# Holding back the fourth and fifth x tile until three quarters of w_kv are in, and multiplying the first two token tiles together

## The chip, the cores and the metric

The kernel is one program for all 8 NeuronCores of one Trainium2 chip. The cores do not talk to each other: core c works on prompt sequence c // 2 (half of its 16 token tiles of 128 rows are the core's own, but keys and values are made for all 16) and on sequence c of the decode batch. The metric is the device time of the slowest core in microseconds (us). In what follows PE is TensorE, DVE is VectorE, ACT is ScalarE, POOL is GpSimd and SP is SyncE, which here does nothing but start transfers and wait.

## What is computed

One layer of a hybrid decoder: y = x + mix @ w_out. The front of the layer, the only part that the change touches, is

```
xn = rmsnorm(x, norm_in)                        # per token, over 2048 features
p  = xn @ w_in                                  # 7760 columns: q, k, v, gates, indexer, convolution
k  = partial_rope(rmsnorm(p["k"], g_k), pos)    # 2 key heads of 128
v  = p["v"]                                     # 2 x 128
ki = partial_rope(rmsnorm(p["k_idx"], g_kidx))  # 64, the indexer's key
wi = p["w_idx"] * scale                         # 16 head weights of the indexer
```

After it come queries and indexer queries, a top-256 selection by indexer score for each query, attention over the selected keys, a short gated convolution, and the output projection. Keys, values and indexer keys are results too.

## The kernel before, in words

The program is five instruction streams, one for each engine, written out by hand and tied together by semaphores; each engine works strictly in the order in which its stream is written. There is no scheduler. The first stage, the one at stake, makes k, v, k_idx and w_idx for 17 token tiles (16 of the prompt, and a last one with the decode tokens). Its weights `w_kv` are 592 columns by 2048 features, read as float32 and cast to bf16 on the way by four transfers on POOL's queue (line 669), one for each quarter of the features, each with a semaphore `d_wkv[j]`. The token tiles of x (128 x 2048 float32, 1 MB each) come on SP's queue (`load_x`, line 587) into five buffers `xst`. Ahead of tiles 3 and 4 SP waits for a count on `s_xs` (lines 595 and 597), which DVE raises when it has normalized tile 0 and tile 1. Behind them on SP's queue stand three small constants and x tiles 5, 6, 7, which wait for the buffers of tiles 0, 1, 2.

A tile goes through these steps, here called by the names in the code:

- ACT `x_square` (L1670, L1672): sum of squares and root of tile t.
- DVE `x_scale` (L1232, L1235): normalizes it to bf16 into `xsb`; raises `s_xs`.
- PE `x_transposes` (L859): sixteen 128 x 128 transposes into two PSUM banks.
- `x_evict`: ACT (L1678) copies the first eight transposes out of PSUM and raises `s_pevA`, DVE (L1242) copies the other eight and raises `s_pevD`.
- PE `kv_mm` (L878, L879): for each of 16 feature blocks a pair of matmuls, 512 and 80 columns wide, into two PSUM banks (banks 0 and 1 for even tiles, 2 and 3 for odd ones); raises `s_kmm`. For tile 0 it waits for each quarter of `w_kv` as it comes to it (lines 876 and 877).
- ACT `kv_evict` (L1690 to L1706): squares for the key norms and copies of v out of PSUM. DVE `kv_norm` (L1255 to L1278) and POOL (L710 to L723) finish the keys; SP stores own tiles (L612, L615, L618).
- PE `kv_transposes` (L888) and ACT `kv_evict_T` (L1712) put the keys into their transposed store.

Two orders matter. ACT's stream opens with `x_square(0)`, `x_square(1)`, `x_evict(0)`, `x_square(2)`, `x_evict(1)`, and then goes for n = 0, 1, ...: `kv_evict(n)`, `x_evict(n + 2)`, the transposed keys of n - 2, and the squares of one or two tiles further on (tile 3 at n = 0, tile 4 at n = 1). DVE's stream has the same shape: `x_scale(2)` stands ahead of `x_evict(1)`. PE's stream is: transposes of tiles 0 and 1, `kv_mm(0)`, transposes of 2, `kv_mm(1)`, transposes of 3, `kv_mm(2)`, and so on. At tile 4 POOL starts the load of the first quarter of the query weights (`load_q(0)`, line 692). After the stage PE goes on to the query projection (L902) and the rest.

Of the kernel before, what the change touches and what calls it, by code (L numbers as in the profile page):

```python
# [39 lines left out]
def build_program():  # L40
# [114 lines left out]
    Wkv = sb([128, 16, 592], BF16)  # L155
# [130 lines left out]
    ps = [psum[:, 512 * i:512 * (i + 1)] for i in range(8)]  # L286
# [76 lines left out]
    def xn_dst(tt):  # L363
        if tt == 16:
            return xnT_own, 1024
        if tt % 2 == 0:
            return xnT_own, (tt // 2) * 128
        return xnT_oth[(tt // 2) % 2], 0
# [167 lines left out]
    with ExitStack() as es:  # L536
        def sem(name):
# [5 lines left out]
        s_fz, s_gb, s_gc = sem("s_fz"), sem("s_gb"), sem("s_gc")  # L543

        d_x = [sem("d_x%d" % j) for j in range(NX)]
        s_sqx, s_sdx, s_rcx, s_xs, s_ptr, s_pevA, s_pevD = [
            sem("s_" + n) for n in ("sqx", "sdx", "rcx", "xs", "ptr", "pevA", "pevD")]

        d_wkv = [sem("d_wkv%d" % j) for j in range(4)]
        d_ko = [sem("d_ko%d" % j) for j in range(NJ)]  # L550
        s_kmm, s_ksq, s_ksd, s_kv, s_kd, s_kst, s_kr, s_kg, s_kb, s_kxt, s_kte = [
            sem("s_" + n) for n in ("kmm", "ksq", "ksd", "kv", "kd", "kst", "kr", "kg", "kb", "kxt", "kte")]
# [29 lines left out]
        @block.sync  # L582
        def _(sp):
            def load_x(tt):
                if tt >= NX:
                    sp.wait_ge(s_xs, tt - NX + 1)
                sp.dma_start(out=xst[tt % NX], in_=tile_rows(tt)).then_inc(d_x[tt % NX], 16)

            load_x(0)
            sp.dma_start(out=grow[0:1, :], in_=norm_in.rearrange("(o c) -> o c", o=1)).then_inc(d_gin, 16)  # L590
            load_x(1)
            sp.dma_start(out=CONST[:, 0:N_ROT], in_=consts[:, 0:N_ROT]).then_inc(d_c, 16)
            load_x(2)

            sp.wait_ge(s_xs, 1)
            load_x(3)
            sp.wait_ge(s_xs, 2)
            load_x(4)
            sp.dma_start(out=CONST[:, N_ROT:], in_=consts[:, N_ROT:]).then_inc(d_cm, 16)
            sp.dma_start(out=ptb, in_=ptab).then_inc(d_ptb, 16)  # L600
            sp.dma_start(out=cm4[0:4, :], in_=cm4_d).then_inc(d_cm4, 16)
            for tt in range(5, 8):
                load_x(tt)
            for n in range(17):
                if n + 8 < 17:
                    load_x(n + 8)
                if own(n):
                    js = n % NJ
                    rows = slice(n * 64, n * 64 + 128)
                    sp.wait_ge(s_kv, n + 1)  # L610
                    dst, src = (v_s, tq[js][0:4, 256:512]) if n == 16 else (v_own[rows, :], tq[js][:, 256:512])
                    sp.dma_start(out=dst, in_=src).then_inc(d_ko[js], 16)  # L612
                    sp.wait_ge(s_kr, n + 1)
                    dst, src = (k_s, tq[js][0:4, 0:256]) if n == 16 else (k_own[rows, :], tq[js][:, 0:256])
                    sp.dma_start(out=dst, in_=src).then_inc(d_ko[js], 16)  # L615
                    sp.wait_ge(s_kb, n + 1)
                    dst, src = (ki_s, tki[js][0:4, :]) if n == 16 else (ki_own[rows, :], tki[js])
                    sp.dma_start(out=dst, in_=src).then_inc(d_ko[js], 16)  # L618

            sp.wait_ge(s_wt, 1)  # L620
            for h in range(4):
                for q in range(4):
                    sp.dma_start(out=WR[32 * h:32 * h + 32, q, :], in_=W2[32 * q:32 * q + 32, h, :]).then_inc(d_wr, 16)
            sp.wait_ge(s_qte, 10)
            sp.dma_start(out=T64[0:64], in_=QIT_s[64:128, :, 0:4]).then_inc(d_q64, 16)
            sp.dma_start(out=T64[64:128], in_=QIT_s[0:64, :, 0:4]).then_inc(d_q64, 16)
            sp.wait_ge(s_Fo, 8)
            sp.dma_start(out=conv_p, in_=CO).then_inc(d_cvo, 16)
            sp.dma_start(out=conv_s, in_=COs).then_inc(d_cvo, 16)


            sp.wait_ge(s_nb, 7)

            def load_xr(j):
                c, p = osteps[j]
                a = j % 4
                if j >= 4:
                    sp.wait_ge(s_oy, j - 3)
                if p < 8:
                    i = TORD[p]  # L640
                    sp.dma_start(out=xr[a], in_=xall[2 * i * 128:(2 * i + 1) * 128, c * 512:(c + 1) * 512]).then_inc(d_xr[a], 16)
                else:
                    sp.dma_start(out=xr[a][:, 0:16].rearrange("p (b t) -> p b t", b=4), in_=x_sT[:, 4 * c:4 * c + 4, :]).then_inc(d_xr[a], 16)

            load_xr(0)
            load_xr(1)
            load_xr(2)
            for j, (c, p) in enumerate(osteps):
                if j + 3 < len(osteps):
                    load_xr(j + 3)  # L650
                a = j % 4
                sp.wait_ge(s_oy, j + 1)
                if p < 8:
                    i = TORD[p]
                    sp.dma_start(out=y_own[i * 128:(i + 1) * 128, c * 512:(c + 1) * 512], in_=yst[a]).then_inc(d_yo[a], 16)
                else:
                    sp.dma_start(out=y_s[:, 4 * c:4 * c + 4, :], in_=yst[a][:, 0:16].rearrange("p (b t) -> p b t", b=4)).then_inc(d_yo[a], 16)

            sp.wait_ge(d_ko[0], 16 * stores_to(16))
            sp.wait_ge(d_ko[2], 16 * stores_to(14))  # L660
            sp.wait_ge(d_cvo, 32)
            for a in range(4):
                sp.wait_ge(d_yo[a], 16 * len(range(a, len(osteps), 4)))
# [184 lines left out]
        def _(pe):  # L848
            def x_transposes(tt):
                pe.wait_ge(s_xs, tt + 1)  # L850
                for half in range(2):
                    if tt >= 1:
                        if half == 0:
                            pe.wait_ge(s_pevA, tt)
                        else:
                            pe.wait_ge(s_pevD, tt)
                    for j in range(8):
                        kt = half * 8 + j
                        ins = pe.transpose(out=psb[6 + half][:, j * 128:(j + 1) * 128],  # L859
                                           in_=xsb[tt % 2][:, kt * 128:(kt + 1) * 128], identity=ident_b)  # L860
                    ins.then_inc(s_ptr, 1)

            def kv_mm(n):
                src, t0 = xn_dst(n)
                bk = 2 * (n % 2)
                pe.wait_ge(s_pevA, n + 1)
                pe.wait_ge(s_pevD, n + 1)
                if n < 2:

                    pe.wait_ge(s_gc, 4)  # L870
                if n >= 2:

                    pe.wait_ge(s_kv, n - 1)
                    pe.wait_ge(s_kst, n - 1)
                for kt in range(16):
                    if n == 0 and kt % 4 == 0:
                        pe.wait_ge(d_wkv[kt // 4], 16)
                    pe.matmul(ps[bk], lhsT=src[:, kt, t0:t0 + 128], rhs=Wkv[:, kt, 0:512], start=kt == 0, stop=kt == 15)  # L878
                    ins = pe.matmul(ps[bk + 1][:, 0:80], lhsT=src[:, kt, t0:t0 + 128], rhs=Wkv[:, kt, 512:592],  # L879
                                    start=kt == 0, stop=kt == 15)  # L880
                ins.then_inc(s_kmm, 1)

            def kv_transposes(n):
                pe.wait_ge(s_kb, n + 1)
                if n >= 2:
                    pe.wait_ge(s_kte, n - 1)
                for j in range(4):
                    ins = pe.transpose(out=psb[4 + n % 2][:, j * 128:(j + 1) * 128], in_=kb[n % NJ][:, j * 128:(j + 1) * 128],  # L888
                                       identity=ident_b)
                ins.then_inc(s_kxt, 1)  # L890
# [271 lines left out]
            pe.wait_ge(s_pc, NPC)  # L1162
            x_transposes(0)
            x_transposes(1)
            for n in range(17):
                kv_mm(n)
                if n + 2 < 17:
                    x_transposes(n + 2)
                if n >= 2:
                    kv_transposes(n - 2)  # L1170
            for m in range(NQ):
                q_mm(m)
                if m < 2:
# [28 lines left out]
            for j, (c, p) in enumerate(osteps):  # L1202
# [9 lines left out]
                if p < 8:  # L1212
                    i = TORD[p]
                    for ft in range(16):
                        ins = pe.matmul(ps[OBANK[j % 4]], lhsT=(MIXA if ft < 8 else MIXC)[:, ft % 8, i * 128:(i + 1) * 128],  # L1215
                                        rhs=WO[c][:, ft, :], start=ft == 0, stop=ft == 15)
                else:

                    for b in range(4):
                        for ft in range(16):  # L1220
                            ins = pe.matmul(ps[OBANK[j % 4]][:, 4 * b:4 * b + 4], lhsT=WO[c][:, ft, b * 128:(b + 1) * 128],
                                            rhs=MIX_s[:, ft, 0:4], start=ft == 0, stop=ft == 15)
# [787 lines left out]
```

## Time and profile before

| | us |
|---|---|
| median of 3 timed runs | 968.73 |
| lowest, highest | 968.28, 1004.63 |
| profiled execution, slowest core (core 2), first to last instruction | 967.0 |
| the same, fastest core (core 7) | 958.8 |
| PE busy on the slowest core | 872.9 (90%) |
| DVE, ACT, POOL busy | 531.6, 507.7, 161.0 |

For the profiled execution there is the span of its cores; what lies around the span is the 1.3 to 1.7 us by which the lowest and the median run stand above it. PE is the busiest engine, but busy shares are averages: in the first 100 us PE waits often, for x, for weights and for ACT, while from about 100 us on it hardly waits. A row of the timeline gives the start in us, the length in us, engine, line, operation, output <- input, the count of instructions merged into it, and in brackets how long the engine had been idle and what ended that.

### The profile page before, as it was taken

Reading aid. Unit: us, or ns where it says so; the run is one execution under the profiler, and the core shown is the slowest. Engines: PE = TensorE matmul, PEld = TensorE weight load, DVE = VectorE, ACT = ScalarE, POOL = GpSimd, SP = SyncE. Lnnn points to the kernel's source line nnn. Section 1 sums busy time; section 2 is a strip of 40 time slices with the busy share of each in tenths; the row PEclk is TensorE's granted clock in tenths of the full one; section 3 lists DMA queues with packets and bytes.
Section 4 is the critical chain, followed back from the end, with each engine's and each line's share of the span. In section 5 each row is a group of like instructions: output and inputs, shape, how many; then the busy total and the mean of one; then the engine's idle time right before and its main releaser. Section 6 shows DMA issues by size and latency. Waiting matters only on the chain.

```text
span 967.0 us, 19246 instructions; the slowest of 8 cores (958.8 to 967.0 us)
## 1 busy us (share of the span) xinstructions
PE 872.9 (90%) x6811; PEld 496.6 (51%) x6878; DVE 531.6 (55%) x1379; ACT 507.7 (53%) x926; POOL 161.0 (17%) x273
## 2 busy tenths in 40 slices
PE   5589899999999999999999999977778886799998
PEld 2356554455557667666754445533333444444444
DVE  3388842268854433445433768998395979212121
ACT  2487942245558997210047664468989885500000
POOL 2046540012112111122000000013111111110000
PEclk9799999999999999999999999999999998899999
DMA  9979439964126879599642222040000006596544
GB/s 203 287 218 200 145 58 145 162 99 79 24 36 119 142 121 161 105 162 163 111 84 49 44 45 44 2 88 1 1 1 2 1 1 98 120 175 174 148 137 111
DMA packets 28734, 98.31 MB, mean 102 GB/s; under 512 B 7257, under 2 KB 9313, under 8 KB 22881
## 3 DMA queue, kind: packets, MB, share of 16 engines
q0 software_dynamic: 9792, 59.05, 36.9%
q1 hardware_dynamic: 18850, 38.02, 13.4%
q8 instruction: 59, 0.97, 0.4%
q14 instruction: 33, 0.27, 0.1%
HBM read 145.22 MB, written 10.81 MB: 161 GB/s over the span
## 4 chain that ended last, share of the span: by engine, by line
PE 71%; ACT 12%; DMA 7%; DVE 5%; issue 3%; POOL 1%; SPq 0%; ACTq 0%; DVEq 0%; POOLq 0%
PE psum L1043 28%; PE psum L1215 11%; PE psum L902 11%; ACT t L1808 3%; DMA t<-w_kv 3%; ACT t L1810 3%; PE psum L952 3%; DVE t L1487 3%; PE psum L878 3%; PE psum L967 2%; DMA t<-xall 2%; PE psum L969 2%; PE psum L931 2%; DMA t<-t 1%; PE psum L1114 1%
## 5 line engine op out<-in xcount | busy, mean ns | idle before, releaser
L1043 PE MATMUL psum<-t,t 128*128 128x384 bf16 (+1 forms) x1920 | 303.9, 312 | 0.0
L1043 PEld LDWEIGHTS psum<-t,t 128*128 128x128 bf16 x1920 | 180.5, 98 | 101.6 <-issue 17.4
L1808 ACT ACTIVATE t<-psum 128x1024 bf16<-128x1024 f32 x140 | 140.8, 1026 | 46.3 <-PE psum L952 33.4
L1487 DVE TENSOR_SCALAR_CACHE_REDUCE t<-t,t 128x512 bf16<-128x512 f32 (+6 forms) x98 | 151.4, 1545 | 2.9
L902 PE MATMUL psum<-t,t 128*128 128x512 bf16 x560 | 127.7, 379 | 0.8
L1215 PE MATMUL psum<-t,t 128*128 128x512 bf16 x500 | 110.4, 379 | 0.7
L1810 ACT ACTIVATE t<-psum 128x1024 bf16<-128x1024 f32 x72 | 73.5, 1023 | 31.5 <-PE psum L969 31.4
L967 PE MATMUL psum<-t,t 128*128 128x512 bf16 x144 | 56.4, 392 | 34.7 <-DVE t L1503 13.8
L1657 DVE TENSOR_TENSOR t<-psum,t 128x512 f32<-128x512 f32 (+1 forms) x36 | 22.8, 635 | 113.6 <-PE psum L1215 102.5
L902 PEld LDWEIGHTS psum<-t,t 128*128 128x128 bf16 x576 | 54.5, 98 | 59.7
L1215 PEld LDWEIGHTS psum<-t,t 128*128 128x128 bf16 x512 | 49.8, 98 | 59.0
L878 PE MATMUL psum<-t,t 128*128 128x512 bf16 x255 | 72.0, 396 | 7.9 <-DMA t<-w_kv 7.9
L1849 ACT ACTIVATE t<-psum 128x384 f32<-128x384 f32 (+1 forms) x48 | 23.1, 481 | 97.4 <-PE psum L1043 97.3
L952 PE MATMUL psum<-t,t 64*128 64x512 bf16 (+1 forms) x304 | 54.6, 372 | 15.9 <-ACT t L1810 11.9
L879 PE MATMUL psum<-t,t 128*128 128x80 bf16 x272 | 55.4, 204 | 1.2 <-issue 0.4
L878 PEld LDWEIGHTS psum<-t,t 128*128 128x128 bf16 x272 | 27.6, 102 | 41.4 <-issue 13.4
L969 PE MATMUL psum<-t,t 128*128 128x512 bf16 x122 | 47.7, 391 | 0.0
L1006 PE MATMUL psum<-t,t 128*128 128x129 bf16 x576 | 45.9, 224 | 0.3 <-ACT t L1810 0.3
L1006 PEld LDWEIGHTS psum<-t,t 128*128 128x128 bf16 x576 | 38.5, 100 | 14.5 <-issue 5.4
L952 PEld LDWEIGHTS psum<-t,t 64*128 64x128 bf16 x304 | 14.3, 93 | 54.5 <-issue 52.1
L1670 ACT ACTIVATE t<-t 128x2048 bf16<-128x2048 f32 x17 | 32.4, 1907 | 17.6 <-DMA t<-xall 17.5
L967 PEld LDWEIGHTS psum<-t,t 128*128 128x128 bf16 x144 | 14.2, 99 | 51.4 <-issue 42.7
(211 smaller groups left out, 1158.5 us busy)
## 6 DMA issues: line engine op xcount, KB each, us to landing
t<-w_f POOLq DMA_DIRECT2D x20, 1024.0 KB, 11.1
t<-xall SPq DMA_DIRECT2D x17, 1024.0 KB, 16.9
t<-w_q POOLq DMA_DIRECT2D x4, 2048.0 KB, 17.9
t<-w_out POOLq DMA_DIRECT2D x4, 2048.0 KB, 18.4
t<-xall SPq DMA_DIRECT2D x32, 256.0 KB, 5.3
y_own<-t SPq DMA_DIRECT2D x32, 256.0 KB, 3.7
t<-w_kv POOLq DMA_DIRECT2D x4, 592.0 KB, 23.0
v_own<-t SPq DMA_DIRECT2D x8, 128.0 KB, 4.8
```

What stands on the lines that cost most here:

```text
L878: pe.matmul(ps[bk], lhsT=src[:, kt, t0:t0 + 128], rhs=Wkv[:, kt, 0:512], start=kt == 0, stop=kt == 15)
L879: ins = pe.matmul(ps[bk + 1][:, 0:80], lhsT=src[:, kt, t0:t0 + 128], rhs=Wkv[:, kt, 512:592], start=kt == 0, stop=kt == 15)
L902: ins = pe.matmul(ps[QBANK[m % 4]], lhsT=xnT_own[:, kt, i * 128:(i + 1) * 128], rhs=(WqB if b_ % 2 else WqA)[:, kt, :], start=kt == 0, sto ...
L952: ins = pe.matmul(dst[:, 512 * e + x * ncol:512 * e + (x + 1) * ncol], lhsT=QIT[64 * e:64 * e + 64, a, TORD[p], q, :], rhs=KIT[64 * e:64 * ...
L967: pe.matmul(half.rearrange("p (h t) -> p h t", h=4), lhsT=KT[:, gg, s_ * 128:(s_ + 1) * 128], rhs=QT[:, 4 * gg:4 * gg + 4, t * 128:(t + 1) ...
L969: ins = pe.matmul(half, lhsT=mask[:, s_ * 128:(s_ + 1) * 128], rhs=ID4, start=False, stop=True)
L1006: ins = pe.matmul(OUT[:, h // 2, h % 2, :], lhsT=PT[ORD[i] % 3][:, 512 * e + 128 * h:512 * e + 128 * (h + 1)], rhs=Vb[:, s_, gg, :], start ...
L1043: ins = pe.matmul(ps[bk][:, 0:nn], lhsT=Wf[l % NF][:, kt, sub * 128:(sub + 1) * 128], rhs=xnT_own[:, kt, c0:c0 + nn], start=kt == 0, stop= ...
L1215: ins = pe.matmul(ps[OBANK[j % 4]], lhsT=(MIXA if ft < 8 else MIXC)[:, ft % 8, i * 128:(i + 1) * 128], rhs=WO[c][:, ft, :], start=ft == 0, ...
L1487: chain(v.tensor_scalar(out=jb[:, 0:nk], in0=IS[p][:, 0:nk], scalar1=bis[:, 6:7], scalar2=None, op0=ALU.is_ge, op1=ALU.add, accum_out=bis[ ...
L1808: ac.activation(out=Rh[ORD[i] % 5], in_=PP[i % 2], func=AF.Relu)._wait_ge(s_qk, ORD[i] + 1).then_inc(s_rl, 1)
L1810: ac.activation(out=PT[ORD[i] % 3], in_=PP[i % 2], func=AF.Exp, scale=SCALE)._wait_ge(s_s, ORD[i] + 1).then_inc(s_ex, 1)
```

## The change

On SP's queue the two waits for `s_xs` ahead of x tiles 3 and 4 go; one wait for `d_wkv[2]`, the third quarter of `w_kv`, takes their place ahead of tile 3. On PE a new function `kv_mm_first` replaces `kv_mm(0)` and `kv_mm(1)`: it waits for both tiles' evictions at its head, and then takes the quarters of `w_kv` in turn, four pairs of matmuls of tile 0 and four of tile 1 for each. The transposes of tiles 2 and 3 both come behind it. From tile 2 on everything stands as it was, and ACT, DVE and POOL run the same streams.

```diff
@@ -592,9 +592,8 @@
             load_x(2)
 
-            sp.wait_ge(s_xs, 1)
+            sp.wait_ge(d_wkv[2], 16)
             load_x(3)
-            sp.wait_ge(s_xs, 2)
             load_x(4)
             sp.dma_start(out=CONST[:, N_ROT:], in_=consts[:, N_ROT:]).then_inc(d_cm, 16)
...
+            def kv_mm_first():
+                for n in range(2):
+                    pe.wait_ge(s_pevA, n + 1)
+                    pe.wait_ge(s_pevD, n + 1)
+                pe.wait_ge(s_gc, 4)
+                for j in range(4):
+                    pe.wait_ge(d_wkv[j], 16)
+                    for n in range(2):
+                        src, t0 = xn_dst(n)
+                        for kt in range(4 * j, 4 * j + 4):
+                            pe.matmul(ps[2 * n], lhsT=src[:, kt, t0:t0 + 128], rhs=Wkv[:, kt, 0:512], start=kt == 0, stop=kt == 15)
+                            ins = pe.matmul(ps[2 * n + 1][:, 0:80], lhsT=src[:, kt, t0:t0 + 128], rhs=Wkv[:, kt, 512:592],
+                                            start=kt == 0, stop=kt == 15)
+                        if j == 3:
+                            ins.then_inc(s_kmm, 1)
+
             def kv_mm(n):
...
-                if n < 2:
-
-                    pe.wait_ge(s_gc, 4)
-                if n >= 2:
-
-                    pe.wait_ge(s_kv, n - 1)
-                    pe.wait_ge(s_kst, n - 1)
+                pe.wait_ge(s_kv, n - 1)
+                pe.wait_ge(s_kst, n - 1)
                 for kt in range(16):
-                    if n == 0 and kt % 4 == 0:
-                        pe.wait_ge(d_wkv[kt // 4], 16)
...
             x_transposes(0)
             x_transposes(1)
-            for n in range(17):
+            kv_mm_first()
+            x_transposes(2)
+            x_transposes(3)
+            for n in range(2, 17):
                 kv_mm(n)
                 if n + 2 < 17:
                     x_transposes(n + 2)
-                if n >= 2:
-                    kv_transposes(n - 2)
+                kv_transposes(n - 2)
```

PE, from the first matmul with `w_kv` (in these rows t_72 is `w_kv`, t_77 the transposed tile 0 and t_78 the transposed tile 1; t_44 is the identity, t_85 and t_86 are the two normalized tiles to transpose). Before:

```order
L878 MATMUL psum<-t_72,t_77 128x512 [waits s_pevA,s_pevD,s_gc,d_wkv0]
...
L878 MATMUL psum<-t_72,t_77 128x512 [waits d_wkv3]
...
L859 MATMUL psum<-t_44,t_85 128x128 [waits s_xs,s_pevA]
...
L878 MATMUL psum<-t_72,t_78 128x512 [waits s_pevA,s_pevD,s_gc]
```

And with the change (the new lines 872 and 873 are the pair in `kv_mm_first`, 886 the one in `kv_mm`, 858 the transposes):

```order
L872 MATMUL psum<-t_72,t_77 128x512 [waits s_pevA,s_pevD,s_gc,d_wkv0]
...
L872 MATMUL psum<-t_72,t_78 128x512
...
L872 MATMUL psum<-t_72,t_77 128x512 [waits d_wkv3]
...
L858 MATMUL psum<-t_44,t_85 128x128 [waits s_xs,s_pevA]
...
L858 MATMUL psum<-t_44,t_86 128x128 [waits s_xs,s_pevA]
...
L886 MATMUL psum<-t_72,t_77 128x512 [waits s_pevA,s_pevD,s_kv,s_kst]
```

The matmuls of tile 1 stand between the quarters of tile 0, and the wait at the head, which was for the evictions of tile 0 alone, is now for those of tile 1 as well.

SP, from x tile 2 (t_82) to x tile 6 (t_81). Before:

```order
L587 DMA t_82<-xall 128x2048
L587 DMA t_83<-xall 128x2048 [waits s_xs]
L587 DMA t_84<-xall 128x2048 [waits s_xs]
L599 DMA t_47<-consts 128x566
L600 DMA t_162<-ptab 128x1
L601 DMA t_157<-cm 4x4
L587 DMA t_80<-xall 128x2048 [waits s_xs]
L587 DMA t_81<-xall 128x2048 [waits s_xs]
```

And with the change:

```order
L587 DMA t_82<-xall 128x2048
L587 DMA t_83<-xall 128x2048 [waits d_wkv2]
L587 DMA t_84<-xall 128x2048
L598 DMA t_47<-consts 128x566
L599 DMA t_162<-ptab 128x1
L600 DMA t_157<-cm 4x4
L587 DMA t_80<-xall 128x2048 [waits s_xs]
L587 DMA t_81<-xall 128x2048 [waits s_xs]
```

The order of the transfers is the same; what tile 3, and with it everything behind it on SP's queue, waits for is another.

## Rows read from the trace of the kernel before

**Rows 1.** Cores: span and mean granted TensorE clock of the slowest.

```profile
core 2: 967.0 us, clock 0.977
```

**Rows 2.** Windows of core 2: stretch, length, busy us (instructions) per engine, clock, DMA.

```profile
38.50:41.90 3.40, 3.35 (x32) 1.98 (x31) 2.25 (x9) 3.37 (x8) 0.80 (x4) 1.00 0.99 328
110.00:630.00 520.00, 513.85 (x4086) 305.33 (x4105) 285.65 (x919) 265.66 (x523) 80.17 (x134) 1.00 0.54 92
```

**Rows 3.** Timeline of PE: the third and the fourth quarter of w_kv.

```profile
29.09 0.59 PE L878 MATMUL psum<-t,t 128*128 128x512 bf16 x1 [3.52 <-DMA t<-w_kv]
...
35.56 0.59 PE L878 MATMUL psum<-t,t 128*128 128x512 bf16 x1 [4.34 <-DMA t<-w_kv]
```

**Rows 4.** Timeline of ACT, 15 to 48 us.

```profile
15.13 1.91 ACT L1670 ACTIVATE t<-t 128x2048 bf16<-128x2048 f32 x1 [3.79 <-DMA t<-xall]
...
28.75 1.91 ACT L1670 ACTIVATE t<-t 128x2048 bf16<-128x2048 f32 x1 [8.96 <-DMA t<-xall]
...
30.99 1.00 ACT L1678 ACTIVATE t<-psum 128x1024 bf16<-128x1024 bf16 x1
37.80 0.28 ACT L1690 ACTIVATE t<-psum 128x128 bf16<-128x128 f32 x1 [5.80 <-PE psum L879]
...
40.39 1.90 ACT L1670 ACTIVATE t<-t 128x2048 bf16<-128x2048 f32 x1
...
46.60 1.02 ACT L1678 ACTIVATE t<-psum 128x1024 bf16<-128x1024 bf16 x1 [1.99 <-PE psum L859]
```

**Rows 5.** Timeline of DVE, 31 to 50 us.

```profile
33.58 0.68 DVE L1242 COPY t<-psum 128x1024 bf16<-128x1024 bf16 x1
...
42.94 2.35 DVE L1235 SCALAR_TENSOR_TENSOR t<-t,t,t 128x2048 bf16<-128x2048 f32 x1
```

**Rows 6.** Chain of waits, 45 to 50 us (start, length, what): PE after an idle stretch.

```profile
45.55 1.86 PE psum L859 x16
...
48.40 0.43 PE psum L878
...
48.90 0.22 PE psum L878
...
49.15 0.22 PE psum L878
```

**Rows 7.** Chain of waits, 0 to 140 us; and ACT's row at its end.

```profile
74.36 21.01 DMA t<-xall
...
95.56 1.91 ACT L1670 ACTIVATE t<-t 128x2048 bf16<-128x2048 f32 x1 [4.80 <-DMA t<-xall]
```

**Rows 8.** Timeline of POOL: the first query weights are requested.

```profile
73.81 0.60 POOL L692 DMA_DIRECT2D t<-w_q  x1
```

**Rows 9.** Timeline of SP's queue: rotation table, x tiles from 2, x tiles 3 and 4.

```profile
2.25 0.82 SPq L592 DMA_DIRECT2D t<-consts  x1
3.11 17.33 SPq L587 DMA_DIRECT2D t<-xall  x3
...
17.67 2.78 SPq L587 DMA_DIRECT2D t<-xall  x2
```

**Rows 10.** DMA issues: rotation table, x tiles 2, 3, 4: KB, us to landing.

```profile
t<-consts SPq DMA_DIRECT2D x1, 568.0 KB, 19.1
...
t<-xall SPq DMA_DIRECT2D x1, 1024.0 KB, 25.5
...
t<-xall SPq DMA_DIRECT2D x1, 1024.0 KB, 17.3
...
t<-xall SPq DMA_DIRECT2D x1, 1024.0 KB, 17.7
```

**Rows 11.** DMA queue of SP, 15.1 to 28.6 us: packets, MB, share of the engines.

```profile
q1 hardware_dynamic: 296, 1.81, 43.9%
```

**Rows 12.** The same queue, 35.5 to 39.0 us.

```profile
q1 hardware_dynamic: 418, 1.17, 98.7%
```

**Rows 13.** Window of core 0, columns as in the windows of core 2.

```profile
38.50:41.90 3.40, 3.40 (x24) 2.28 (x23) 1.64 (x6) 3.37 (x12) 0.02 (x1) 0.50 0.99 343
```

## The prediction

> **What bounds the kernel now.** I read the cores first, then the windows, then the chain of waits and the timelines of the engines up to 100 us. Core 2 ends last, at 967.0 us [rows 1]. From 110 to 630 us its PE is busy 513.85 of 520 us at the full granted clock [rows 2]: there PE is the bound, so when the front of the program ends later or earlier, the end moves with it, nearly one to one. The change touches only the front, so the question is when the pipeline of token tiles gets going.
>
> In the front four things show. First, tile 0's matmuls wait for w_kv: they go on with its third quarter at 29.1 us and with its fourth at 35.5, after waits of PE of 3.52 and 4.34 us [rows 3]. Secondly, ACT stands still for 8.96 us until x tile 2 is in, squares it at 28.75, and only behind that square evicts tile 1, at 30.99 [rows 4]. Thirdly, ACT then waits 5.80 us for tile 0's matmuls, begins kv_evict(0) at 37.80, and works in its fixed order from there: the square of tile 3 at 40.39 [rows 4], for which DVE normalizes at 42.94 [rows 5], PE transposes at 45.55 [rows 6] and ACT evicts at 46.60 [rows 4]. Every later tile hangs on this sequence. Fourthly, there is a later hole: an x tile requested at 74.36 takes 21.01 us, and ACT waits 4.80 us for it [rows 7]; the load of query weights requested at 73.81 stands beside it [rows 8].
>
> The sum is made on the profiled execution, 967.0 us; the median of the runs shown is 968.73, 1.7 us above it, and I add the change of the one to the other.
>
> **The change part by part: SP.** Tiles 3 and 4 are requested from 17.67 to about 20.1 us now [rows 9], and the three constants and tile 5 right behind. Then they will be requested just behind 29.0. What does that free? Tile 2, requested ahead of all of them, lands at 3.1 + 25.5 = 28.6 us; tile 3 at 17.7 + 17.3 = 35.0; tile 4 at 20.1 + 17.7 = 37.8 [rows 9, 10]. They land one after the other. Tile 1 is in at 15.1 [rows 4]. From there to 28.6 SP's queue moved 1.81 MB [rows 11], of which tile 2 (1.05 MB) and the rotation table ahead of it (0.58 MB) [rows 10] are 1.63. So tiles 3 and 4 took next to nothing from tile 2 or from w_kv before 28.6: they stood in line anyway. I take the landings of tile 2 and of the third quarter as unchanged. The bound on the other side: the table is in at 2.3 + 19.1 = 21.4 us [rows 9, 10], and if tile 2 then moved at the rate at which the queue later moved 1.17 MB in 3.5 us [rows 12], it would need 3.1 us and land at 24.5.
>
> Tile 3 lands no sooner than 29.1 + 3.1 = 32.2 us, and no later than 29.1 + 17.3 = 46.4, if a request always takes as long as it took now. I take 36, one us after the old landing, since the bytes are the same and the queue is empty for a short time only. Nobody misses it there: ACT asks for tile 3 at 45.7 by the sum below. The fourth quarter of w_kv, which has the engines to itself in that gap, may land sooner than 35.5; it is not wanted before 42. So SP's part costs nothing and earns nothing; what covers it is PE's new head.
>
> **PE's new head.** kv_mm_first begins when both engines have evicted tile 1. ACT does that from 30.99 to 31.99 [rows 4], DVE from 33.58 to 34.26 [rows 5], both behind their work on tile 2. So the first matmul with w_kv comes at 34.3 us. Before, tile 0 had three of its quarters behind it by then, done under the waits for weights [rows 3]. That cover is gone, and all 16 pairs of tile 0, with 12 of tile 1 between them, start when only the last 4 were left.
>
> How fast do they go? After an idle stretch PE began again at 45.55; pairs came every 0.50 us (48.40, 48.90) and from there every 0.25 us (48.90, 49.15) [rows 6]: 3.35 us at the lower level. PE will have been idle since the transposes of tile 1, so I take 7 pairs at 0.50 (3.5 us) and the rest at 0.25. Tile 0 is done after 28 pairs: 34.3 + 3.5 + 21 x 0.25 = 43.0 us, and tile 1 after 32, at 44.0. Bounds: all 28 pairs at 0.25, 41.3; all at 0.50, 48.3.
>
> **ACT.** kv_evict(0) begins at 43.1 in place of 37.80: **5.3 us later**. The square of tile 3 stands 40.39 - 37.80 = 2.6 us behind it [rows 4] and comes at 45.7. Tile 1 gives nothing back: its kv_evict stands behind that square in ACT's order, whenever its matmuls ended. From the square on I keep the old distances [rows 4 to 6]: DVE normalizes tile 3 at 48.2, PE transposes it at 50.9, after an idle stretch and at the lower clock as before, ACT evicts it at 52. From there each engine finds the order that it had. Later x tiles are requested when a buffer comes free, and the query weights when POOL is done with tile 4, so both move by the same 5.3 us, and the hole of 4.80 us with them.
>
> The sum: 967.0 + 5.3 = 972.3 us on core 2, and 968.73 + 5.3 = **974.0 us**.
>
> **The request itself.** By the rows a request is held back only while it would have stood in line. The Trainium skill says in "DMA: Bandwidth & Descriptors", Rules for kernel authors, that a transfer should be issued early and waited for late; by that, holding tiles 3 to 5 back is a loss in itself, and the time would be that of the third rival.
>
> **The rivals.**
>
> 1. *The clock stays low for longer.* Core 0 still shows half the granted clock from 38.5 to 41.9 us, where core 2 has the full one [rows 13, 2]. If all 28 pairs run at 0.50, tile 0 is done at 48.3, 10.6 us later than before: 979.3. For it: PE comes out of a longer idle stretch than at 45.55. Against it: from 34.3 on the pairs follow each other without a wait, as they did then, where 3.35 us were enough. Chance 0.13, from 977 up.
>
> 2. *The hole takes it up: not slower.* ACT's wait of 4.80 us at 95.56 is for one x tile [rows 7]. If that tile keeps its landing time, because transfers pace it and not the tiles' work, a delay of up to 4.80 us vanishes in the hole. It decides at whether the request at 74.36 moves. With the low bound of 41.3 for tile 0 the delay is 3.6 us, and nothing is left of it: 968.7; with 5.3, 0.5 us is left: 969.2. Against it: that request stands behind the store of tile 4's keys, and the query weights, with which it shares the engines, behind the same tile; both move. Chance 0.10, from 967 to 969.5.
>
> 3. *The x tiles come too late.* At the upper bound tile 3 lands at 46.4 and not in time for 45.7: 0.7 us more, 974.7. For it: two requests 2.4 us apart took nearly the same time, 17.3 and 17.7 [rows 10]. Against it: that was time in line. This is what the skill's rule named above comes to here. Chance 0.05.
>
> 4. *The transfers do give way, as the change means them to.* Tile 2 lands at 24.5, the evictions of tile 1 end 4.1 us sooner, kv_mm_first begins at 30.2, and tile 0 is done at 38.9: 1.2 us later than before, 969.9. So even at the bound there is no gain, since PE must do 28 pairs in one go. Chance 0.12, from 969.5 to 971.5.
>
> My own case, a delay of 3 to 8 us, has 0.57; 0.03 is left for what I don't see.
>
> **The numbers.** 974.0 is the likeliest. The range from 967.5 to 979.5 takes in rivals 2 to 4 and the bound of rival 1; about 0.15 is left outside. A change of 2%, about what a measurement of this kernel can tell from no change, is 19.4 us; no case comes near it on either side: faster 0.01, same 0.97, slower 0.02.
>
> **What would show it.** In the profile after: the first L872 at about 34.3 us, just after DVE's copy of tile 1 (L1242); PE free of waits for w_kv; ACT's first kv_evict at about 43.1, waiting for PE; the square of tile 3 at about 45.7 with no wait for x; the transposes of tile 3 at about 50.9; ACT's hole of some 4.8 us near 101. A first L872 well before 33 us, or ACT's first kv_evict before 39, would make the prediction wrong, and so would a hole that has gone.

## The result and the profile after

The change made the kernel slower by less than one per cent. The runs of the changed kernel have a median of 976.41 us, and their ratio to runs of the kernel before on the same chip is **1.0077, interval 1.0061 to 1.0094**; on the 968.73 us of the prediction that is 7.5 us. The forecast, 974.0 us, is a ratio of 1.0054. (The median of all seven runs of before on that chip, 987.04 us, holds runs in which one die was disturbed; ratios here leave such runs out.) The direction and the chain of causes came as forecast; the size did not: +5.3 was said, about +7.5 came.

In the profiled execution of after, 975.7 us, the slowest core is now core 7, and core 2, on which the prediction was worked out [rows 1], is close behind. The view by cores (span, mean granted clock):

```profile
core 2: 973.8 us, clock 0.977
...
core 7: 974.1 us, clock 0.980
```

Core 2 went from 967.0 to 973.8 us: +6.8. Its chain of waits (start, length, what) from the landing of x tile 2 on:

```profile
2.73 24.98 DMA t<-xall
27.85 2.01 ACT t L1680 x2
30.45 2.23 issue
32.68 0.69 DVE t L1252
33.72 0.59 PE psum L872
34.38 0.43 PE psum L872
34.87 0.43 PE psum L872
...
38.32 0.43 PE psum L872
38.81 0.41 PE psum L872
...
43.64 0.63 ACT t L1700 x4
44.68 0.43 ACT t L1712
45.33 1.00 ACT t L1688
46.34 1.90 ACT t L1680 x2
48.78 2.44 DVE t L1245
51.47 1.86 PE psum L858 x16
53.33 0.43 PE psum L886
...
55.80 0.43 PE psum L886
...
81.81 21.05 DMA t<-xall
103.05 2.01 ACT t L1680 x2
```

Read it downwards. Tile 2 is still requested early and still lands just before 28 us; ACT squares it (L1680), and only behind DVE's work on tile 2 comes DVE's copy of tile 1 (L1252), at 32.68. PE's first matmul with `w_kv` (L872) follows at 33.72. From there the starts of the pairs are 0.49 us apart up to 38.8 and 0.25 us apart behind that. ACT's first `kv_evict` (L1700) comes at 43.64, the square of tile 3 at 46.3. PE's transposes of tile 3 (L858) come at 51.47, again slow, and so are the first pairs of tile 2 (L886), up to 56. Near the end stands the late x tile of [rows 7]: requested at 81.81 in place of 74.36, and as long on its way (21.05 us, before 21.01).

The same on ACT, with the idle time before an instruction and what ended it in brackets:

```profile
27.85 1.91 ACT L1680 ACTIVATE t<-t 128x2048 bf16<-128x2048 f32 x1 [8.57 <-DMA t<-xall]
...
43.64 0.28 ACT L1700 ACTIVATE t<-psum 128x128 bf16<-128x128 f32 x1 [12.55 <-PE psum L873]
...
45.33 1.00 ACT L1688 ACTIVATE t<-psum 128x1024 bf16<-128x1024 bf16 x1
46.24 1.90 ACT L1680 ACTIVATE t<-t 128x2048 bf16<-128x2048 f32 x1
...
103.05 1.91 ACT L1680 ACTIVATE t<-t 128x2048 bf16<-128x2048 f32 x1 [2.88 <-DMA t<-xall]
```

ACT waits 12.55 us for PE where it waited 5.80 [rows 4], and not at all for tile 3, which is there when it is squared at 46.24.

Windows of core 2 after (stretch, length, busy us and instructions of PE, PEld, DVE, ACT, POOL, then granted clock, DMA share, GB/s):

```profile
33.50:39.50 6.00, 5.56 (x24) 2.56 (x26) 0.00 (x0) 0.00 (x0) 0.00 (x0) 1.00 0.97 319
50.00:56.50 6.50, 5.04 (x30) 3.24 (x32) 4.07 (x12) 3.21 (x4) 1.10 (x5) 0.53 0.59 177
60.00:75.00 15.00, 11.74 (x105) 7.71 (x106) 11.98 (x25) 14.15 (x32) 3.08 (x14) 0.89 0.55 169
110.00:630.00 520.00, 513.83 (x4104) 306.02 (x4124) 285.46 (x919) 269.99 (x544) 85.58 (x144) 1.00 0.55 94
```

From 110 to 630 us PE is as full as before, 513.83 us to 513.85 [rows 2]: the loss is made ahead of that stretch, and carried through it.

One core is a small sample: in the forecast it was the one that happened to end last. So I also read the start of the same rows on all eight cores and took the mean, here in us:

| mean of 8 cores | before | after | difference |
|---|---|---|---|
| first matmul with `w_kv` | 22.1 | 34.0 | +11.9 |
| square of tile 2 | 28.2 | 28.2 | 0.0 |
| first `kv_evict` | 37.4 | 43.5 | +6.1 |
| square of tile 3 | 40.0 | 46.1 | +6.1 |
| square of tile 5 | 54.5 | 61.6 | +7.1 |
| square of tile 12 | 85.0 | 92.5 | +7.5 |
| ACT's wait for tile 13 | 3.7 | 3.8 | +0.1 |
| square of tile 13 | 94.4 | 102.8 | +8.4 |
| span | 962.2 | 971.4 | +9.2 |

Most of the loss is there at the first `kv_evict`; 1.4 us more come from there to tile 12, and 0.9 between tiles 12 and 13, of which ACT's wait at the hole is only 0.1; the times, with +7.5, show less of this last part than the one execution.

### The profile page after: what moved, and what is told of

Same layout as the page of the kernel before. It is cut to its first block, busy times and chain, and to the rows that moved or that the text cites. A ratio compares the mean times of both kernels' runs of the same rounds, so it can differ in the third digit from the quotient of the medians.

```text
span 974.0 us, 19311 instructions; the slowest of 8 cores (968.1 to 974.1 us)
## 1 busy us (share of the span) xinstructions
PE 877.4 (90%) x6878; PEld 496.3 (51%) x6878; DVE 532.0 (55%) x1379; ACT 508.0 (52%) x926; POOL 159.0 (16%) x273
## 4 chain that ended last, share of the span: by engine, by line
PE 73%; ACT 11%; DMA 6%; DVE 6%; issue 3%; SPq 0%; POOL 0%; ACTq 0%; DVEq 0%; POOLq 0%
PE psum L1051 28%; PE psum L1225 11%; PE psum L910 11%; DMA t<-xall 5%; ACT t L1818 3%; PE psum L886 3%; ACT t L1820 3%; PE psum L960 3%; DVE t L1497 3%; PE psum L975 2%; PE psum L977 2%; PE psum L939 2%; DMA t<-t 1%; PE psum L1122 1%; PE psum L1014 1%
## 5 line engine op out<-in xcount | busy, mean ns | idle before, releaser
L1051 PEld LDWEIGHTS psum<-t,t 128*128 128x128 bf16 x1920 | 180.6, 98 | 101.6 <-issue 17.3
L910 PE MATMUL psum<-t,t 128*128 128x512 bf16 x576 | 130.0, 379 | 0.0
L1225 PE MATMUL psum<-t,t 128*128 128x512 bf16 x512 | 111.5, 379 | 0.0
L1820 ACT ACTIVATE t<-psum 128x1024 bf16<-128x1024 f32 x72 | 73.5, 1023 | 31.5 <-PE psum L977 31.5
L975 PE MATMUL psum<-t,t 128*128 128x512 bf16 x144 | 56.4, 392 | 33.3 <-DVE t L1513 13.8
L910 PEld LDWEIGHTS psum<-t,t 128*128 128x128 bf16 x576 | 54.5, 98 | 59.7
L1667 DVE TENSOR_TENSOR t<-psum,t 128x512 f32<-128x512 f32 (+1 forms) x36 | 22.8, 635 | 113.6 <-PE psum L1225 105.3
L1225 PEld LDWEIGHTS psum<-t,t 128*128 128x128 bf16 x512 | 49.8, 98 | 59.0
L960 PE MATMUL psum<-t,t 64*128 64x512 bf16 (+1 forms) x304 | 54.6, 372 | 16.0 <-ACT t L1820 11.9
L886 PE MATMUL psum<-t,t 128*128 128x512 bf16 x240 | 65.5, 394 | 0.0
L977 PE MATMUL psum<-t,t 128*128 128x512 bf16 x144 | 56.5, 392 | 0.0
L887 PE MATMUL psum<-t,t 128*128 128x80 bf16 x240 | 48.6, 203 | 0.0
L1014 PEld LDWEIGHTS psum<-t,t 128*128 128x128 bf16 x576 | 38.4, 100 | 14.5 <-issue 5.4
L960 PEld LDWEIGHTS psum<-t,t 64*128 64x128 bf16 x304 | 14.3, 93 | 54.6 <-issue 52.2
L1680 ACT ACTIVATE t<-t 128x2048 bf16<-128x2048 f32 x17 | 32.4, 1906 | 17.2 <-DMA t<-xall 17.2
L975 PEld LDWEIGHTS psum<-t,t 128*128 128x128 bf16 x144 | 14.2, 99 | 51.5 <-issue 42.9
L1245 DVE SCALAR_TENSOR_TENSOR t<-t,t,t 128x2048 bf16<-128x2048 f32 x17 | 40.1, 2358 | 0.6
```

The source lines that it names most:

```text
L910: ins = pe.matmul(ps[QBANK[m % 4]], lhsT=xnT_own[:, kt, i * 128:(i + 1) * 128], rhs=(WqB if b_ % 2 else WqA)[:, kt, :], start=kt == 0, sto ...
L960: ins = pe.matmul(dst[:, 512 * e + x * ncol:512 * e + (x + 1) * ncol], lhsT=QIT[64 * e:64 * e + 64, a, TORD[p], q, :], rhs=KIT[64 * e:64 * ...
L975: pe.matmul(half.rearrange("p (h t) -> p h t", h=4), lhsT=KT[:, gg, s_ * 128:(s_ + 1) * 128], rhs=QT[:, 4 * gg:4 * gg + 4, t * 128:(t + 1) ...
L977: ins = pe.matmul(half, lhsT=mask[:, s_ * 128:(s_ + 1) * 128], rhs=ID4, start=False, stop=True)
L1014: ins = pe.matmul(OUT[:, h // 2, h % 2, :], lhsT=PT[ORD[i] % 3][:, 512 * e + 128 * h:512 * e + 128 * (h + 1)], rhs=Vb[:, s_, gg, :], start ...
L1051: ins = pe.matmul(ps[bk][:, 0:nn], lhsT=Wf[l % NF][:, kt, sub * 128:(sub + 1) * 128], rhs=xnT_own[:, kt, c0:c0 + nn], start=kt == 0, stop= ...
```

## The experiments

Each is timed in five rounds beside the kernel before on the same chip. Means over the cores are of the row starts in the profiled execution, as above; "tile 3" is the start of its square on ACT.

| kernel | ratio, interval | first `kv_evict` | tile 3 | tile 5 | tile 12 |
|---|---|---|---|---|---|
| before | | 37.4 | 40.0 | 54.5 | 85.0 |
| after | 1.0077 (1.0061 to 1.0094) | 43.5 | 46.1 | 61.6 | 92.5 |
| matmuls alone | 1.0069 (1.0056 to 1.0083) | 44.0 | 46.5 | 62.1 | 92.7 |
| request alone | 0.9959 (0.9944 to 0.9974) | 34.0 | 36.6 | 51.0 | 81.1 |
| tile 1 evicted first | 0.9966 (0.9953 to 0.9979) | 33.6 | 36.5 | 51.7 | 81.9 |
| the same, old request | 1.0025 (1.0014 to 1.0036) | 37.2 | 40.4 | 55.5 | 85.6 |
| tile by tile | 1.0072 (1.0056 to 1.0088) | 40.9 | 46.2 | 61.9 | 92.7 |
| old order behind the wait | 1.0029 (1.0017 to 1.0041) | 40.9 | 43.5 | 58.5 | 88.8 |
| PE kept busy before the head | 1.0055 (1.0040 to 1.0070) | 42.4 | 45.0 | 60.4 | 91.0 |
| and before tile 3's transposes | 1.0049 (1.0031 to 1.0067) | 42.5 | 45.1 | 59.1 | 89.2 |
| request alone, table later | 0.9956 (0.9943 to 0.9969) | 31.5 | 34.4 | 50.5 | 81.1 |

### The two halves of the change, each alone

The first kernel keeps PE's new order and takes back SP's two waits:

```diff
-            sp.wait_ge(d_wkv[2], 16)
+            sp.wait_ge(s_xs, 1)
             load_x(3)
+            sp.wait_ge(s_xs, 2)
             load_x(4)
```

> The new matmul order with the old requests of x tiles 3 and 4. Theory A (the delay is PE's: the first matmul with w_kv waits for tile 1's evictions, which stand behind tile 2): first such matmul at 34.3 us, ACT's first kv_evict at about 43.5, ratio to before 1.006 to 1.009, the same as the whole change. Theory B (part of the delay comes from the later requests): 1.000 to 1.005.

Measured: 1.0069, the first `kv_evict` at 44.0. All the loss is in PE's order; with it, the request neither adds to the loss nor softens it.

The second makes SP's edit in the kernel before, and leaves PE as it was:

> The old matmul order with the new request of x tiles 3 and 4. Theory A, with what the changed kernel's trace shows (fourth quarter of w_kv in at about 31.3 us in place of 35.4): tile 0's last 8 pairs run from 29.1 without the wait of 4.34 us, ACT's first kv_evict at 33.5 in place of 37.8, 4.3 us sooner, x tile 3 in at about 35.3 and just in time for its square at 36.1: ratio 0.995 to 0.997 (964 to 966 us). The prediction's own step (the request earns nothing): 1.000. Theory B (a later request is a loss): 1.001 to 1.005.

Measured: **0.9959**, a gain of about 4 us. PE and then ACT on core 2 of this kernel:

```profile
28.29 0.59 PE L877 MATMUL psum<-t,t 128*128 128x512 bf16 x1 [3.43 <-DMA t<-w_kv]
...
31.49 0.58 PE L877 MATMUL psum<-t,t 128*128 128x512 bf16 x1 [1.06 <-DMA t<-w_kv]
```

```profile
28.12 1.91 ACT L1669 ACTIVATE t<-t 128x2048 bf16<-128x2048 f32 x1 [8.59 <-DMA t<-xall]
...
33.71 0.28 ACT L1689 ACTIVATE t<-psum 128x128 bf16<-128x128 f32 x1 [2.35 <-PE psum L878]
...
36.31 1.90 ACT L1669 ACTIVATE t<-t 128x2048 bf16<-128x2048 f32 x1
```

The third quarter of `w_kv` and tile 2 come about as they did (28.29 and 28.12 us; 29.09 in [rows 3] and 28.75 in [rows 4]), as the prediction took them. But the fourth quarter is there at 31.5 and not at 35.56 [rows 3], since tiles 3 and 4 move beside it only from 29 us on, and that quarter is what ACT's first `kv_evict` waits for in the old order: 33.71 in place of 37.80 [rows 4]. The DMA queues of core 2 from 15 to 29 us show the exchange (q0 carries `w_kv`, q1 is SP's; packets, MB, share of the engines), before and then with the request alone:

```profile
q0 software_dynamic: 307, 1.29, 58.2%
q1 hardware_dynamic: 310, 1.91, 44.4%
```

```profile
q0 software_dynamic: 367, 1.57, 68.1%
q1 hardware_dynamic: 248, 1.45, 33.2%
```

By 29 us 0.28 MB more of `w_kv` is through, and 0.46 MB less of x. The Trainium skill says in "DMA: Bandwidth & Descriptors", Rules for kernel authors, that a transfer should be issued early and its wait put late. Here, with two queues that share the engines, requesting two tiles about 10 us later gained 0.4%, since what gave way to them was the transfer that was wanted first; the measurement decides.

### Is it the quarters, or the wait at their head?

The whole change, but ACT and DVE evict tile 1 ahead of their work on tile 2, so that the head of PE's new order needs x tile 2 no more:

```diff
             x_evict(0)
-            x_scale(2)
             x_evict(1)
+            x_scale(2)
...
             x_evict(0)
-            x_square(2)
             x_evict(1)
+            x_square(2)
```

> The whole change, with tile 1's evictions ahead of tile 2's square on ACT and of tile 2's scaling on DVE. Theory A: the first matmul with w_kv at about 23 us, the pairs follow the quarters of w_kv, the last eight begin at 31.3 to 32 and ACT's first kv_evict comes at about 34 in place of 43.5: the loss turns into a gain, ratio 0.995 to 0.998. Theory C (doing both tiles by quarters is itself the loss, wherever it starts): 1.003 or more.

Measured: 0.9966. ACT on core 2:

```profile
22.12 1.02 ACT L1688 ACTIVATE t<-psum 128x1024 bf16<-128x1024 bf16 x1 [1.54 <-PE psum L858]
28.91 1.91 ACT L1680 ACTIVATE t<-t 128x2048 bf16<-128x2048 f32 x1 [5.76 <-DMA t<-xall]
...
33.76 0.28 ACT L1700 ACTIVATE t<-psum 128x128 bf16<-128x128 f32 x1 [2.51 <-PE psum L873]
```

Tile 1 is evicted at 22.12, before tile 2 is in, and PE's pairs run under the waits for weights again. Two lines that are not in the change turn its loss into a gain: the loss hung on the eviction of tile 1 behind x tile 2.

Whose gain is it then? The same kernel with SP's old waits:

> This is e3_evict_first with SP's two old waits back, so that tiles 3 and 4 are requested when DVE has normalized tiles 0 and 1, at about 18 and 20 us, as in the kernel before; PE keeps the quarters of both tiles, ACT and DVE evict tile 1 ahead of their work on tile 2. It asks whether the gain of e3 (0.9966) comes from the request or from the quarters with tile 1 evicted early. If it all comes from the request (my theory): the fourth quarter of w_kv lands near 35.4 again, PE waits for it, and of the 32 pairs the last eight come behind it, at about 0.50 us each or 0.25: tile 1's last pair ends at about 38 to 40, ACT's first kv_evict comes at 36.5 to 38.5, the square of tile 3 at 39.5 to 41 (before: 40.0 in the mean of the cores), and the ratio is 0.998 to 1.003. If the quarters earn it: the first kv_evict near 33.6 as in e3, the square of tile 3 at 36.5, ratio 0.995 to 0.998.

Measured: 1.0025. PE and ACT on core 2:

```profile
34.81 0.59 PE L873 MATMUL psum<-t,t 128*128 128x512 bf16 x1 [4.41 <-DMA t<-w_kv]
...
38.71 1.36 PE L859 MATMUL psum<-t,t 128*128 128x128 bf16 x16
```

```profile
37.04 0.28 ACT L1701 ACTIVATE t<-psum 128x128 bf16<-128x128 f32 x1 [7.25 <-PE psum L874]
```

The fourth quarter is late again, and the first `kv_evict` is back at the old time. So the request earns the gain, and the quarters of both tiles earn nothing by themselves: behind the fourth quarter stand eight pairs instead of four, and tile 2's transposes wait for them. The time lies 2.4 us above before, while tile 12 is only 0.6 us later in the mean of the cores; no run here shows where the rest arises.

### The order behind the wait

The wait at the head stays, but PE then does all pairs of tile 0, then all of tile 1, and then the transposes of tile 2:

```diff
-                for j in range(4):
-                    pe.wait_ge(d_wkv[j], 16)
-                    for n in range(2):
+                for n in range(2):
+                    for kt in range(16):
+                        if n == 0 and kt % 4 == 0:
+                            pe.wait_ge(d_wkv[kt // 4], 16)
```

> The whole change, but after the common wait tile 0's 16 pairs come first and then tile 1's 16. Theory A: tile 0 is done 12 pairs sooner than with the quarters in turn, at about 40.5 in place of 43.5, so 3.0 us of the loss come back: ratio 1.003 to 1.006. If the order of the pairs does not matter and only the start does: as the whole change, 1.0077.

Measured: 1.0072, outside what was expected. ACT on core 2:

```profile
40.13 0.28 ACT L1699 ACTIVATE t<-psum 128x128 bf16<-128x128 f32 x1 [8.99 <-PE psum L873]
...
44.54 1.02 ACT L1687 ACTIVATE t<-psum 128x1024 bf16<-128x1024 bf16 x1 [2.62 <-PE psum L858]
45.46 1.90 ACT L1679 ACTIVATE t<-t 128x2048 bf16<-128x2048 f32 x1
```

The first `kv_evict` does come 3 us sooner, but ACT then stands 2.62 us before the eviction of tile 2 (L1687), whose transposes are behind all 32 pairs; tile 3 is squared no sooner. In the change two gates fall together at about 45 us, and opening one shows the other.

So the next kernel puts the transposes of tile 2 back between the two tiles, as in the kernel before (`kv_mm_first(n)` does one tile here, and waits at tile 0 for the evictions of both):

```diff
-            kv_mm_first()
+            kv_mm_first(0)
             x_transposes(2)
+            kv_mm_first(1)
             x_transposes(3)
```

> The whole change, but behind the common wait for both tiles' evictions PE works in the old order: tile 0, transposes of tile 2, tile 1, transposes of tile 3. Theory A2 (what counts is when tile 2's transposes are done, since ACT evicts tile 2 ahead of tile 3's square; in the kernel that went tile by tile they still stood behind 32 pairs): ACT's first kv_evict at about 41, the square of tile 3 at 43.2 to 43.6 in place of 46.1, 2.7 us of the loss come back: ratio 1.004 to 1.006. If the late start alone set the time: 1.0077, as the whole change.

Measured: 1.0029, a little better than expected, tile 3 at 43.5. Tile 3 is 3.5 us later than in before, and 2.6 us sooner than with the quarters in turn and tile 2's transposes behind all 32 pairs. From the kernel with the request alone, where tile 3 is at 36.6, this one differs only by the wait at the head: the wait costs 6.9 us, and 6.8 by the times (0.9959 to 1.0029). So the whole change adds up, by the ratios, from about 4.0 us gained by the request, 6.8 lost by the wait, and 4.6 lost by PE's order behind it (1.0029 to 1.0077).

### The lower rate of PE

The forecast took seven pairs at 0.50 us, and after showed eleven on core 2, and a longer second stretch. Here PE does 38 matmuls that nobody reads while it waits for the head, so that it doesn't come out of an idle stretch:

```diff
             x_transposes(1)
+            warm(38)
             kv_mm_first()
```

> The whole change, with 38 matmuls (128 x 512) that nobody reads on PE while it waits for tile 1's evictions. Theory D (what the loss exceeds the forecast by is time at the lower clock level: 11 pairs at 0.50 us where 7 were reckoned): first pairs at 0.25 us, ACT's first kv_evict at about 41 in place of 43.5, square of tile 3 at about 43.5: ratio 1.004 to 1.006. If the clock plays no part: 1.0077.

Measured: 1.0055, the first `kv_evict` at 42.4, 1.1 us sooner than in after, where 41 had been expected. On some cores the head still began slowly, at the first `kv_evict` up to 43.7. A second kernel adds 26 such matmuls ahead of the transposes of tile 3:

> As before, and 26 more such matmuls between the transposes of tile 2 and those of tile 3. Theory D: the transposes of tile 3 take 0.9 us in place of 1.9 and tile 2's pairs come at 0.25 us from the first, 2.5 to 3.5 us more come back by the square of tile 5: ratio 1.001 to 1.003. If only the first stretch at the lower level counts: 1.004 to 1.006.

Measured: 1.0049, less gained back than expected: it lies where the time should be if only the first stretch counts, and its interval overlaps that of the previous kernel and that of after; so the trace has to carry the reading. A window of core 2 of this kernel, its columns as above:

```profile
50.00:56.50 6.50, 4.85 (x48) 2.79 (x46) 4.85 (x11) 4.96 (x14) 3.61 (x7) 1.00 0.66 211
```

The granted clock is 1.00 where after had 0.53. Counting the 512-column matmuls of at least 0.55 us up to 130 us in the timelines of all cores, without those that nobody reads, gives a mean of 18.8 in after, 11.9 with the head kept busy, and 4.4 with both. Fourteen pairs fewer at 0.25 us each are 3.5 us; at tile 12 this kernel is 3.3 us ahead of after. The time gave back 2.7 us (1.0077 to 1.0049), so of the loss about a third goes when PE keeps its rate, and the rest stays. Before has as many slow pairs, 19.0, but 14.3 of them run before 45 us, most of them under the waits for weights of [rows 3], where they cost less.

### A version that goes further with the request

Since the request was the half that earned, the rotation table, which stands ahead of tile 2 [rows 9], goes behind tile 3 too, and DVE waits for it only ahead of the first key norm; PE has the old order:

```diff
             load_x(1)
-            sp.dma_start(out=CONST[:, 0:N_ROT], in_=consts[:, 0:N_ROT]).then_inc(d_c, 16)
             load_x(2)
 
             sp.wait_ge(d_wkv[2], 16)
             load_x(3)
+            sp.dma_start(out=CONST[:, 0:N_ROT], in_=consts[:, 0:N_ROT]).then_inc(d_c, 16)
```

> The old matmul order with the new request (the kernel that ran at 0.9959), and the rotation table (0.58 MB) requested behind x tile 3 in place of ahead of x tile 2; DVE waits for it only ahead of the first key norm. Theory E (up to 31 us the queues' bytes set the pace): x tile 2 in at 24 to 25 us, third and fourth quarter of w_kv at 26 to 27 and 29 to 30, ACT's first kv_evict at 31.5 to 32.5 in place of 34: ratio 0.993 to 0.995. If the share of w_kv's queue sets the pace whatever SP asks for: 0.996.

Measured: 0.9956, no more than the request alone, and less than expected. Tile 2 is squared at 22.8 us in the mean, and the first `kv_evict` comes at 31.5, 2.5 us sooner than with the request alone; but then DVE, on core 2:

```profile
37.54 0.18 DVE L1254 RECIPROCAL t<-t 128x3 f32<-128x3 f32 x1 [4.75 <-DMA t<-consts]
...
39.47 2.35 DVE L1234 SCALAR_TENSOR_TENSOR t<-t,t,t 128x2048 bf16<-128x2048 f32 x1
```

It waits 4.75 us for the table, and the scaling of tile 3 stands behind it; at tile 12 nothing is left of the lead. Both versions are faster than before and after.

## Why the prediction was right or wrong

**What bounds the kernel: right.** PE's long stretch is unchanged, and what the front lost came out at the end.

**SP's part: right for this change, too broad as it stood.** Tile 2 lands as before, tile 3 is never waited for, and the change with the old waits takes the same time. But "SP's part costs nothing and earns nothing" was right only because PE's new order covered it. The prediction saw that the fourth quarter may land sooner and set it at nothing, "not wanted before 42": in the old order it is wanted at once, and worth 0.4%. Rival 4's premise, that tile 2 comes sooner, fell for the request: tile 2 had the table ahead of it, not tiles 3 and 4 beside it. It did come 5.4 us sooner when the table moved. The reading that failed is that tiles 3 and 4 "took next to nothing from tile 2 or from w_kv": it held for tile 2, but the 0.18 MB that the subtraction left for them was too little. With them held back, SP's queue moved 0.46 MB less between 15 and 29 us, and `w_kv` 0.28 MB more.

**The start of PE's head: right.** 33.72 on core 2, 34.3 said, by the chain that was named: tile 1's copies behind the work on tile 2. Evicting tile 1 first removed the loss.

**The lower rate: the term that was mis-sized.** The prediction took "7 pairs at 0.50 (3.5 us)" from 3.35 us in [rows 6]. Core 2 had eleven, about 5.4 us; four more at 0.25 us are +1.0, the earlier start is -0.6, and the first `kv_evict` is 0.5 later than said, 43.64 for 43.1: +5.8 in place of +5.3. PE's timeline shows how unlike the stretches are in what stands ahead of them. Before, at the transposes of [rows 6]:

```profile
45.55 1.86 PE L859 MATMUL psum<-t,t 128*128 128x128 bf16 x16 [2.48 <-DVE t L1235]
```

and after, at the new head and at the transposes of tile 3:

```profile
33.72 0.59 PE L872 MATMUL psum<-t,t 128*128 128x512 bf16 x1 [12.08 <-DVE t L1252]
...
51.47 1.86 PE L858 MATMUL psum<-t,t 128*128 128x128 bf16 x16 [6.02 <-DVE t L1245]
```

PE had stood for 2.48 us there and for 12.08 and 6.02 here. The prediction named the longer idle stretch as what speaks for its rival 1, and then took the length that it had read behind the short one. The idle time alone does not decide. Before, at the transposes of tile 5, PE had stood for 2.46 us and went on at its full rate, 1.05 us for the sixteen in place of 1.86:

```profile
60.51 1.05 PE L859 MATMUL psum<-t,t 128*128 128x128 bf16 x16 [2.46 <-DVE t L1235]
```

What else does, no run here settles. Rival 1 itself, all 28 pairs at 0.50, did not come.

**"As before" for the second stretch: the same term, missed again.** PE's transposes of tile 3 start at 51.47 (50.9 said), and the lower rate lasts from there to about 56.3, 4.8 us where [rows 6] show 3.35: six slow pairs in place of three, 0.75 us. A third such stretch follows at the transposes of tile 5, which take 0.81 us longer than before:

```profile
67.14 1.86 PE L858 MATMUL psum<-t,t 128*128 128x128 bf16 x16 [3.15 <-DVE t L1245]
```

From 60 to 75 us the granted clock is 0.89, and the same window of before is

```profile
60.00:75.00 15.00, 14.33 (x146) 9.30 (x150) 13.65 (x31) 14.81 (x41) 7.85 (x16) 1.00 0.79 250
```

Together these carry core 2 from +5.8 at tile 3 to +7.5 at tile 9, as much as the times say. So of what the forecast of +5.3 lacked, 0.5 us stands at the first `kv_evict`, and 1.6 in two later stretches that the prediction put at no change. That from tile 3 on "each engine finds the order that it had" was right of the order and wrong of the rate: PE stood idle longer, 6.02 and 3.15 us in place of 2.48 and 2.46, and came back slower.

**ACT's order: right, with a gate unseen.** That tile 1 gives nothing back, and the 2.6 us from the first `kv_evict` to the square of tile 3, came as said. But the prediction put the whole delay of ACT on tile 0's last pair. Tile 2's transposes, done just before ACT comes to them, are a gate at the same time; with both opened, by the old order behind the wait, the delay at tile 3 is 3.5 us.

**The hole moves along: right, and rival 2 fell.** The late request came 7.45 us later and took 21.05 us; ACT's wait at it is 2.88 us on core 2, 3.8 in the mean of the cores (before 3.7). Nothing was taken up by it.

**Rival 3 fell**: ACT does not wait for tile 3.

**What stays open.** From tile 12 to the end the cores' mean goes from +7.5 to +9.2 in the profiled execution, and the slowest core only by 7.1, since it stood 4.8 us above the mean of the cores in before and 2.7 in after. No run here tells apart how much of this belongs to the change and how much to the one execution; the ratio of the times says 7.5.

## What to carry to other kernels

When work is moved from under one wait to behind another, price it by the row with the nearest idle time ahead of it, and again for each stretch that the move makes idle later; and give the price a range, since PE came back slow after 2.48 us of idle time here and at its full rate after 2.46. When two halves of a change come together, ask of each what it would be worth without the other: here a request that gained 0.4% was covered by an order that lost 0.7%, and the two lines that would have let both stand were in two other engines. Before requesting early, look which transfer is wanted first and shares the engines with it.

## What the runs showed of the hardware

The granted clock in the windows and the spacing of the pairs do not agree in the first stretch. From 33.5 to 39.5 us the record of core 2 after shows 1.00 while pairs come every 0.49 us, the spacing that goes with a granted clock of 0.53 in the window from 50 us on; all eight cores show 1.00 in that first window. There the spacing is the evidence, not the clock column. The Trainium skill warns of such records in "TensorE: Matmul & The Clock Gate", Seeing it yourself: not every event of the clock in a trace is to be trusted. This trace agrees, by the 0.49 us beside the 1.00.

How long the lower rate lasts differs between stretches of one kernel: 3.35 us [rows 6], about 5.4 us at the new head, and 4.8 us from 51.47; behind 2.46 us of idle time, before at 60.51, there was none. The same page of the Trainium skill, in Part 1: The HAM clock gate, says that the number of slow matmuls at a start differs from run to run of one kernel. No run here shows that from one execution to another, but it differs between cores: on the eight cores of after, six to ten rows of 512 columns and at least 0.55 us stand before 45 us, and six to thirteen behind (a few rows are missing from the records).

Holding two tiles back on one queue moved another queue's transfer by 4 us: with tiles 3 and 4 requested later, the fourth quarter of `w_kv` came at 31.5 us in place of 35.6.
